# A down projection that opens each half with its plain fp32 row block

## The edit

The raw row block becomes the first product of each half, so it carries the start flag of the accumulation for expert 0. Before it TensorE waits for the high part and the fp32 quarter (actT_hi) and for the block that holds the row block. The wait for the low part (actT_out) stands behind the row block of the first half. The number of products is the same.

```
-                        pe.wait_ge(m["actT_out"], p * EPG + (e + 1))
+                        pe.wait_ge(m["actT_hi"], p * (2 * EPG) + (2 * e + 2))
                         for half in range(2):
                             if e == 0 and not first_pass:
                                 pe.wait_ge(m["x_moved"], p * 4 + (2 * half - 1))
                             banks = [ps[:, BANK_Y + 2 * half + n, :] for n in range(2)]
-                            for k in (0, 1, 3, 2):
-                                if k == 3:
-                                    j = 4 * order.index((e, "d")) + 2 * half + 1
-                                    wait_landed(pe, l, p, j)
-                                    w = raw_half(moe_slot(l, j), 1).rearrange("p (n c) -> p n c", n=2)
-                                    for n in range(2):
-                                        mm(banks[n], actT32[:, e % 2, :], w[:, n, :], start=False, stop=False)
-                                    continue
+                            j = 4 * order.index((e, "d")) + 2 * half + 1
+                            wait_landed(pe, l, p, j)
+                            w = raw_half(moe_slot(l, j), 1).rearrange("p (n c) -> p n c", n=2)
+                            for n in range(2):
+                                mm(banks[n], actT32[:, e % 2, :], w[:, n, :], start=e == 0, stop=False)
+                            if half == 0:
+                                pe.wait_ge(m["actT_out"], p * EPG + (e + 1))
+                            for k in range(3):
                                 between(3 * half + k)
                                 w = weights(2, 512)
                                 for n in range(2):
                                     last = product(banks[n], pick_parts(actT[e % 2], ALL, k), pick_parts(w, ALL, n),
-                                                   e == 0 and k == 0, e == EPG - 1 and k == 2)
+                                                   False, e == EPG - 1 and k == 2)
                                 last.then_inc(m["used"], 1)
```

## The program it belongs to

```
for e in range(N_EXPERTS):
    a = jax.nn.silu(h @ w_gate[e]) * (h @ w_up[e])
    y = y + combine[:, e:e + 1] * (a @ w_down[e]).astype(jnp.float32)
return x + y.reshape(B, S, D).astype(x.dtype)
```

## Baseline

| | before |
|---|---|
| median of 3 executions | 1494.37 us (1493.32 to 1494.83) |
| profiled execution, its own time | 1497.71 us |
| span of the profile | 1495.9 us |
| TensorE matmul busy (PE) | 1412.1 us (94%) |
| VectorE busy (DVE) | 1313.2 us (88%) |
| ScalarE busy (ACT) | 1031.1 us (69%) |
| bytes moved by DMA | 471.53 MB, mean 315 GB/s |
| chain that ended last | PE 43%, DVE 32%, issue 11%, DMA 6%, ACT 5% |

### One profiled run, no edit

How to read it: one execution, slowest core, us unless ns; L and a number is a source line. 1 busy time by engine, 2 the same in 40 slices (tenths; PEclk the granted TensorE clock), 3 DMA queues, 4 the chain that set the end, 5 groups by cost and what they waited for, 6 DMA issues and landing times.

```text
span 1495.9 us, 20662 instructions
## 1 busy us (share of the span) xinstructions
PE 1412.1 (94%) x6622; PEld 1096.8 (73%) x6622; DVE 1313.2 (88%) x1707; ACT 1031.1 (69%) x1361; POOL 15.6 (1%) x29
## 2 busy tenths in 40 slices
PE   8999999999799999999999999979999999999998
PEld 8998787577676776776777767667677777677775
DVE  4798989965899999999999977789999999899995
ACT  5443434154687878887887866588887877788783
POOL 0000100000000000000000000000000000000000
PEclk9999999999899999999999999989999999999999
DMA  8964543444499999999998993269999999999995
GB/s 224 363 226 162 169 132 102 136 166 170 150 347 408 418 405 388 408 415 368 409 418 355 418 405 139 83 250 369 412 415 359 403 416 409 374 410 384 398 419 208
DMA packets 125963, 471.53 MB, mean 315 GB/s; under 512 B 19898, under 2 KB 39820, under 8 KB 92724
## 3 DMA queue, kind: packets, MB, share of 16 engines
q1 hardware_dynamic: 124356, 466.85, 81.5%
q10 hardware_dynamic: 1520, 3.59, 0.7%
HBM read 468.30 MB, written 4.21 MB: 316 GB/s over the span
## 4 chain that ended last, share of the span: by engine, by line
PE 43%; DVE 32%; issue 11%; DMA 6%; ACT 5%; DVEq 1%; SPq 0%; ACTq 0%; POOL 0%
DVE ring_lo L1247 23%; PE ps L1998 8%; PE ps L2000 7%; PE ps L1999 7%; PE ps L2409 4%; ACT split_hi L778 3%; PE ps L2080 3%; PE ps L2375 3%; DVE cat L1247 3%; DMA ring<-in_w_up 3%; PE ps L2376 3%; DMA ring<-in_w_down 2%; DVE x_sb L1769 1%; DMA ring<-in_w_gate 1%; PE ps L2306 1%
## 5 line engine op out<-in xcount | busy, mean ns | idle before, releaser
L1247 DVE TENSOR_TENSOR ring_lo<-ring,split_hi 128x1024 fp32r<-128x1024 f32 x796 | 925.4, 1214 | 76.0 <-ACT split_hi L778 74.8
L778 ACT ACTIVATE split_hi<-ring 128x1024 fp32r<-128x1024 f32 x796 | 788.4, 1050 | 92.0 <-DMA ring<-in_w_down 31.4
L2375 PE MATMUL ps<-split_hi,cat 128*128 128x512 f32 x1024 | 413.3, 404 | 11.0 <-DVE ring_lo L1247 9.8
L2376 PE MATMUL ps<-ring_lo,cat 128*128 128x512 f32 x1024 | 404.3, 395 | 0.0
L1998 PE MATMUL ps<-split_hi,cat 128*128 128x512 f32 (+1 forms) x592 | 252.7, 427 | 36.9 <-DVE cat L1247 36.0
L2375 PEld LDWEIGHTS ps<-split_hi,cat 128*128 128x128 f32 x1024 | 194.8, 190 | 72.9 <-DVE ring_lo L1247 30.6
L2000 PE MATMUL ps<-split_hi,cat 128*128 128x512 f32 (+1 forms) x592 | 233.7, 395 | 0.0
L1999 PE MATMUL ps<-ring_lo,cat 128*128 128x512 f32 (+1 forms) x592 | 233.2, 394 | 0.0
L2376 PEld LDWEIGHTS ps<-ring_lo,cat 128*128 128x128 f32 x1024 | 195.1, 191 | 38.2
L1998 PEld LDWEIGHTS ps<-split_hi,cat 128*128 128x128 f32 x592 | 113.2, 191 | 88.0 <-DVE ring_lo L1247 46.6
L1999 PEld LDWEIGHTS ps<-ring_lo,cat 128*128 128x128 f32 x592 | 113.7, 192 | 28.1 <-issue 8.1
(11 more groups left out here) (238 smaller groups left out, 1054.7 us busy)
## 6 DMA issues: line engine op xcount, KB each, us to landing
ring<-in_w_gate SPq DMA_DIRECT2D x128, 1024.0 KB, 8.5
ring<-in_w_up SPq DMA_DIRECT2D x128, 1024.0 KB, 11.9
ring<-in_w_down SPq DMA_DIRECT2D x128, 1024.0 KB, 10.3
ring<-in_w_in_e SPq DMA_DIRECT2D x16, 1024.0 KB, 5.8
ring<-in_w_out_e SPq DMA_DIRECT2D x16, 1024.0 KB, 5.1
ring<-in_w_in_e SPq DMA_DIRECT2D x30, 512.0 KB, 5.0
ring<-in_pool_w_o SPq DMA_DIRECT2D x4, 1024.0 KB, 10.9
ring<-in_w_in_e SPq DMA_DIRECT2D x12, 256.0 KB, 6.2
```

Of the source, the lines that this page charges most:

```text
L778: return nc.scalar.activation(out, in_, ACT.Copy, scale=scale)
L1247: return tt(dst, full, hi.bitcast(F32), ALU.subtract)
L2375: mm(ps[:, bank, :], tokens, hi[:, k, :], start=q == 0 and k == 0, stop=False)
L2376: last = mm(ps[:, bank, :], tokens, lo[:, k, :], start=False, stop=q == 7 and k == 1)
```

## Timing with the edit

The kernel now needs 1.2% less time.

The kernel went from 1493.84 us to 1477.80 us (1475.22 to 1479.31), each the median of 4 executions: the ratio is 0.9881, 95% interval 0.9867 to 0.9896, 16.0 us less.

The account below looks back on a forecast made before the run. TensorE's entry waits were the time to save, limited by VectorE, busy 36.9 of 40 us, and nearly full transfers. Of 36 us, 13 were put through: 1494.4 - 13 = about 1481 us, range 1467 to 1493.

Parts of the forecast that it names:

- TensorE stands at the entry of a down projection for the low part of the turned activation, 36 us in all.: Before the high-by-high products at L1998 TensorE idled 36.9 us, 36.0 until VectorE's subtraction wrote the low part.
- The row block needs neither low part, its weights have landed, and its 1.5 us fill the wait without a new instruction.: At the entry, the plain fp32 row block, about 1.5 us a half, fills the wait; at most 36 us go.
- In the second half the order alone changes.: The second half of each down projection has no such wait, so only the order of its products changes there.
- 13 of the 36 us reach the end.: Of the 36 us of entry waits, 10 to 18 us shorten the kernel, likeliest 13.
- The rest comes back as waits for weights.: Where the transfers already run at 419 GB/s, a saved TensorE wait returns as a wait for weights.
- The sum had waits alone.: The forecast sum took 13 us of saved entry waits from 1494.4 us and had no term for TensorE's clock.
- the dip in bandwidth: A stretch at 376 GB/s against 419, laid to the ring being freed too slowly; earlier TensorE work can fill it.

## Review

### Why the prediction was right, and what it left out

The prediction was 1481 us (1467 to 1493), faster; measured 1477.8 us.

- *TensorE stands at the entry of a down projection for the low part of the turned activation, 36 us in all.* Right. The idle time before the first products that read that part fell from 36.9 to 0.8 us.
- *The row block needs neither low part, its weights have landed, and its 1.5 us fill the wait without a new instruction.* Right. The block now starts 0.23 us after the last gate matmul, and the products behind it 1.43 us later. Only one of the 128 row block matmuls waited for a transfer, 0.4 us. With the same order but the wait left at the entry the kernel took 1497.7 us, no faster than the 1494.0 us beside it: the place of the wait makes the gain.
- *In the second half the order alone changes.* Right, and it is worth nothing measurable: with the first half changed alone the kernel took 1475.6 us.
- *13 of the 36 us reach the end.* Measured 16.0 with the clock's part (last point) in it; without that part the filled waits brought some 11 to 17 us, by the estimate below. So the share was near, but it was chosen and not worked out from a row: that it came so near is in part luck.
- *The rest comes back as waits for weights.* Half right. ScalarE's waits for gate, up and down weights rose from 66.6 to 90.9 us (the sums of its three waits for these transfers), and the transfers' share of the chain from 6% to 15%. On TensorE itself other waits came back: for the low rows of the gate, which ScalarE writes between its splits of weights (8.6 to 18.5 us), and for the rows of the sorted tokens, which VectorE writes (1.3 to 7.7 us). TensorE's waits for split weights rose only from 18.2 to 20.0 us in all. Both of the grown waits go with the load of the stream: when 512 KB more were copied per expert and nothing else was changed, they stood at 17.2 and 7.1 us. Beside these copies the change gave 8 to 10 us in place of 16. That supports the ceiling of the stream as one cause; it does not show that it is the only one.
- *The sum had waits alone.* This is what it left out. The granted clock stood at 0.96 in one of the stretches it was built on, and the dip in bandwidth there was put down to the ring alone. A pass handles 128 sorted tokens with four experts. In three of four middle passes of the profile before, TensorE ran at 1.2 GHz in place of 2.4 for some 3.4 us behind the longest wait, the 1.87 to 1.89 us at the entry of the first expert, and such passes took 126.1 to 126.8 us against 124.6 us without the fall. With the change the profile shows 1.00 over both long stretches of expert work. Keeping it up is no gain by itself that can be told from noise: three useless matmuls in the longest wait kept the clock up there, but it then fell behind a later wait in two of the four passes, and the kernel took 1492.9 us against 1494.0 us (ratio 0.9989, 0.9971 to 1.0006).

The main cause of the 16 us is that work which does not read the late tile now runs while TensorE would stand and wait for it. At full clock all through, a middle pass takes 124.6 us with no row block moved, 123.4 with that of the first expert moved, 122.1 with all four; with the first expert's alone moved the kernel took 1486.8 us, 7.1 less at the same median granted clock (0.983), where useless matmuls in six of the same eight waits gave 1.1. A pass in which the clock falls takes 1.1 to 2.4 us more than one of the same kernel in which it holds.

How much of the 16 us is clock is an estimate. Over 25 executions of the kernel before, the time falls by some 1.1 us for each 0.001 of mean granted clock. Their median clock was 0.983, that of the changed kernel 0.987, so 4 to 5 of its 16 us may be clock and 11 to 12 the filled waits. With the first half changed alone (0.9845) under 2 of 18.3 us are clock and 16 to 17 are filled waits. The runs do not narrow it further.

What is left in a middle pass of 122.1 us is little for any engine: TensorE is busy 119.6 us of it and VectorE 118.6, and its 48 blocks of 1 MB need some 120 us at the 418 to 420 GB/s of the fullest fortieth (some 37 us) of each run's span (an estimate from these rows). So a further saved wait meets three limits that lie close together, and the runs do not tell which binds first. In "DMA: Bandwidth & Descriptors" (Bandwidth) the Trainium skill puts the ceiling of the ports at 435 GB/s, and the share of a core at about 358 GB/s when both cores of an HBM domain stream. One core runs here, and its 408 to 419 GB/s over long stretches agree with the first: they are near that ceiling.

### What to carry to other kernels

Where an engine waits at a stage's entry for several inputs, look for the work in that stage that needs only the early ones, run it first, and set the late wait behind it: order without moving the wait gave nothing. Then count what the saved wait can bring: it ends at the next limit, so look at how full the weight stream and how busy the other engines already are. A wait on TensorE may also cost clock behind it, which a row with a granted clock under 1.00 tells beforehand.

### What the runs showed of the hardware

TensorE's clock fell to half behind a wait of only 1.87 us, and not each time: in the kernel before it held in one of four middle passes with the same wait, and with that wait cut to 0.6 us by useless matmuls it fell in two of four behind the next, of 1.6 us. In the changed kernel it held at 1.00 behind a wait of 2.49 us. So the length of the wait alone does not tell. The timeline of the kernel before shows the step inside one run of equal matmuls; their starts are 0.23 us apart up to 680.51 and 0.43 us from 680.89 on:

```profile
679.26 0.49 PE L1998 MATMUL ps<-split_hi,cat 128*128 128x512 f32 x1 [1.87 <-DVE cat L1247]
...
680.28 0.39 PE L1999 MATMUL ps<-ring_lo,cat 128*128 128x512 f32 x1
680.51 0.58 PE L2000 MATMUL ps<-split_hi,cat 128*128 128x512 f32 x1
680.89 0.63 PE L1998 MATMUL ps<-split_hi,cat 128*128 128x512 f32 x1
681.32 0.63 PE L1999 MATMUL ps<-ring_lo,cat 128*128 128x512 f32 x1
```

The Trainium skill gives both spacings for 512 columns in "TensorE: Matmul & The Clock Gate" (Wait — 56ns, not 53.3ns?): 426.7 ns with the array cold, 215.7 ns warm. The trace agrees for the first (0.43 us) and shows 0.23 us for the second.
